# Second pass over the experts: units stored and streamed in eight orders in turn

### What is the reference?

```python
def peer_ffn(xn, w_pq, sub_keys1, sub_keys2, expert_down, expert_up):   # 256 tokens, D = 1024, 128 x 128 experts
    ...                                                # product keys choose 16 experts for each of 8 heads
    g = jax.nn.softmax(top_s, axis=-1)
    u = expert_down[eidx]
    a = jax.nn.gelu(jnp.einsum('thkd,td->thk', u, xb), approximate=False)
    coef = (g * a.astype(jnp.float32)).astype(xb.dtype)
    return jnp.einsum('thk,thkd->td', coef, expert_up[eidx])

def reference(...):
    x = first_block(...)       # mixer, cross attention, then h = h + peer_ffn(...) and a norm
    return second_block(x, ...)  # two more mixers and two dense ffns
```

### What does the change do?

The order of the 1024 numbers in each stored unit of `expert_up` is changed, by one of eight permutations in turn (unit c takes way c % 8, the last two units way 0), and the matmuls of the second pass walk over the unit with an access pattern that undoes it. So the sums in PSUM are the same numbers as before.

- way 0: as before.
- way 1: the 512 columns are read backwards.
- way 2: read forwards, but written backwards into the PSUM bank.
- way 3: the halves are interleaved, so each reads every second word (step 8 bytes).
- ways 4, 5, 6: `p (b a) -> p a b` with b = 32, 16 and 2: each word read lies 16, 32 or 256 words (64, 128 or 1024 bytes) from the one before, 32, 16 or 2 of them in a row, and then the walk begins again one word further.
- way 7: blocks of 16 words in reverse order, forwards within each.

The permutation is applied when the inputs are packed, before the launch. Loads, splits (ScalarE and VectorE walk over the stored unit in order), the count of matmuls and their sizes, and all waits are as they were.

```diff
+WAYS = 8
+def way_of(c):
+    return c % WAYS if c < P - 2 else 0
+
+def streamed(x, way, half):
+    if way == 3:
+        return x.rearrange("p (t h) -> p t h", h=2)[:, :, half]
+    x = x[:, half * 512:(half + 1) * 512]
+    if way in (1,):
+        return x[:, ::-1]
+    if way in (4, 5, 6):
+        return x.rearrange("p (b a) -> p a b", b={4: 32, 5: 16, 6: 2}[way])
+    if way == 7:
+        return x.rearrange("p (a b) -> p a b", b=16)[:, ::-1, :]
+    return x
...
-                out, cs = banks[2 * half + tb][:, :], slice(half * 512, (half + 1) * 512)
-                first = pe.matmul(out, c_hi, w[0][:, cs], start=(c == 0), stop=False)
-                pe.matmul(out, c_hi, w[1][:, cs], start=False, stop=False)
-                mm = pe.matmul(out, c_lo, w[0][:, cs], start=False, stop=(c == P - 1))
+                way = way_of(c)
+                out = banks[2 * half + tb][:, ::-1] if way == 2 else banks[2 * half + tb][:, :]
+                w_hi, w_lo = [streamed(x, way, half) for x in w]
+                first = pe.matmul(out, c_hi, w_hi, start=(c == 0), stop=False)
+                pe.matmul(out, c_hi, w_lo, start=False, stop=False)
+                mm = pe.matmul(out, c_lo, w_hi, start=False, stop=(c == P - 1))
...
+    up_units = np.array(g["expert_up"][0].reshape(P, P, UNIT))
+    for c in range(P):
+        unit = np.empty((P, UNIT), np.float32)
+        unit[:, stored(way_of(c))] = up_units[c]      # where the streamed walk will look for it
+        up_units[c] = unit
```

More of the change, by code:

```diff
@@ L100, with stored, streamed_np @@
 N_CONST = _c
+def way_of(c):
[11 more added lines that the diff above has]
+    return x
+def stored(way):
+    at = np.arange(1024).reshape(1, 1024)
+    places = np.zeros(1024, int)
+    for half in range(2):
+        places[half * 512:(half + 1) * 512] = streamed_np(at, way, half).reshape(-1)
+    if way == 2:
+        places = places.reshape(2, 512)[:, ::-1].reshape(-1)
+    return places
+def streamed_np(x, way, half):
+    if way == 3:
+        return x[:, half::2]
+    x = x[:, half * 512:(half + 1) * 512]
+    if way == 1:
+        return x[:, ::-1]
+    if way in (4, 5, 6):
+        return x.reshape(1, {4: 32, 5: 16, 6: 2}[way], -1).transpose(0, 2, 1)
+    if way == 7:
+        return x.reshape(1, 32, 16)[:, ::-1, :]
+    return x
 def residual_turns(stage, n, first, begun=0):
@@ L2886, in pack @@
     down_units = g["expert_down"][0].reshape(P, P, KD, P).transpose(0, 3, 2, 1).reshape(P, P, UNIT)
-    experts = np.concatenate([down_units, g["expert_up"][0].reshape(P, P, UNIT)], 0)
+    up_units = np.array(g["expert_up"][0].reshape(P, P, UNIT))
[3 more added lines that the diff above has]
+        up_units[c] = unit
+    experts = np.concatenate([down_units, up_units], 0)
     return {
```

### Where does the old version spend its time?

The page is one execution under the profiler, slowest core; times in us unless marked ns, Lnnn a source line. Parts: engine busy times, 40 slices in busy tenths (PEclk is TensorE's granted clock), DMA queues, the critical chain, the costliest instruction groups (busy, mean ns, idle before and its releaser), DMA issues.

```text
span 1656.4 us, 30352 instructions
## 1 busy us (share of the span) xinstructions
PE 1638.3 (99%) x11922; PEld 1530.8 (92%) x11922; DVE 1256.4 (76%) x1945; ACT 964.8 (58%) x1244; POOL 243.1 (15%) x333
## 2 busy tenths in 40 slices
PE   8999999999999999999999999999999999999999
PEld 8999999999999999988888888999999888899997
DVE  6875467999999777777676777887899565779974
ACT  7786565545555777655555454786645357565542
POOL 0000000003757677310110100000000000100000
PEclk9999999999999999999999999999999999999999
DMA  8445354766555566777777776633555544345553
GB/s 307 153 153 178 105 180 140 232 228 213 188 182 190 195 204 205 270 239 242 243 242 243 239 241 226 225 129 134 197 192 191 201 163 146 128 157 203 201 190 116
DMA packets 73805, 323.41 MB, mean 195 GB/s; under 512 B 8663, under 2 KB 9047, under 8 KB 55744
## 3 DMA queue, kind: packets, MB, share of 16 engines
q1 hardware_dynamic: 58736, 285.18, 50.5%
q0 software_dynamic: 5568, 19.38, 3.8%
q10 hardware_dynamic: 9360, 16.92, 2.7%
HBM read 303.62 MB, written 17.83 MB: 194 GB/s over the span
## 4 chain that ended last, share of the span: by engine, by line
PE 86%; DVE 10%; ACT 2%; DMA 1%; issue 1%; ACTq 0%; SPq 0%; DVEq 0%
PE bank L647 15%; PE bank L649 15%; PE bank L648 15%; PE bank L1048 7%; PE bank L1049 7%; PE bank L1050 7%; PE bank L980 4%; PE bank L983 4%; PE bank L984 4%; DVE lo_u L2382 3%; DVE oh L2395 2%; PE bank L992 1%; DVE pos L2279 1%; PE bank L634 1%; DVE wlo L1997 1%
## 5 line engine op out<-in xcount | busy, mean ns | idle before, releaser
L1649 ACT ACTIVATE hi_u<-raw_u 128x1024 fp32r<-128x1024 f32 x256 | 272.0, 1063 | 250.9 <-PE bank L1048 161.0
L1997 DVE TENSOR_TENSOR wlo<-raw,whi 128x2048 fp32r<-128x2048 f32 (+1 forms) x141 | 314.7, 2232 | 100.8 <-PE bank L647 79.5
L1413 ACT ACTIVATE whi<-raw 128x2048 fp32r<-128x2048 f32 x137 | 263.2, 1921 | 72.8 <-PE bank L647 69.7
L980 PE MATMUL bank<-xh,hi_u 128*128 128x256 f32 x1024 | 290.6, 284 | 2.8 <-DVE lo_u L2382 2.3
L983 PE MATMUL bank<-xl,hi_u 128*128 128x256 f32 x1024 | 285.3, 279 | 0.0
L984 PE MATMUL bank<-xh,lo_u 128*128 128x256 f32 x1024 | 285.2, 279 | 0.0
L2382 DVE TENSOR_TENSOR lo_u<-raw_u,hi_u 128x1024 fp32r<-128x1024 f32 x192 | 238.1, 1240 | 43.5 <-PE bank L980 33.2
L647 PE MATMUL bank<-nh,whi 128*128 128x256 f32 x904 | 251.8, 279 | 0.4 <-DVE wlo L1997 0.4
L649 PE MATMUL bank<-nh,wlo 128*128 128x256 f32 x904 | 250.4, 277 | 0.0
L648 PE MATMUL bank<-nl,whi 128*128 128x256 f32 x904 | 250.4, 277 | 0.0
L1048 PE MATMUL bank<-hi_u,chi 128*128 128x512 f32 x512 | 199.5, 390 | 0.3 <-DVE lo_up L2382 0.3
(11 more groups left out here) (440 smaller groups left out, 3464.4 us busy)
## 6 DMA issues: line engine op xcount, KB each, us to landing
raw<-in_weights SPq DMA_DIRECT2D x138, 1024.0 KB, 4.8
raw_u<-in_experts SPq DMA_DIRECT2D x256, 512.0 KB, 4.2
aside<-a_out ACTq DMA_DIRECT2D x64, 256.0 KB, 3.5
a_in<-aside POOLq DMA_DIRECT2D x64, 256.0 KB, 3.7
const<-in_const SPq DMA_DIRECT2D x1, 1409.0 KB, 9.2
const<-in_const POOLq DMA_DIRECT2D x1, 1409.0 KB, 8.0
h<-in_x SPq DMA_DIRECT2D x2, 512.0 KB, 5.0
raw<-in_weights SPq DMA_DIRECT2D x2, 512.0 KB, 7.8
```

Source lines behind the costliest of these rows:

```text
L980: mm = pe.matmul(out, w[0][:, kp], xh[:, k, :], start=(k == 0), stop=False)
L1413: a(A(whi[:, n % HIGH, :], raw[:, n % RAW, :], ACT.Copy), S("weights_hi"))
L1649: a(A(hi_u[:, u % HIGH_U, :], raw_u[:, u % RAW_U, :], ACT.Copy), S("unit_high"))
L1997: v(V.tensor_tensor(wlo[:, n % LOW, place], raw[:, n % RAW, place], whi[:, n % HIGH, place].bitcast(F32), ALU.subtract), S("weights_split" ...
```

### What were the times without the change?

| what | value |
|---|---|
| time, median of 2 runs | 1658.96 us (1656.34 to 1661.58) |
| profiled execution, span | 1656.4 us |
| TensorE matmul busy | 1638.3 us, 99% of the span |
| VectorE busy | 1256.4 us, 76% |
| ScalarE busy | 964.8 us, 58% |
| second pass, first and last start of its matmuls | 685.8 and 1034.7 us |
| granted TensorE clock, all 40 slices | 9 (tenths; 9 is 90% or more) |

### Faster or slower?

Change in run time: +7.4%.

The changed kernel takes 1781.38 us, median of 2 runs (1779.95 to 1782.81), against 1658.96 us: a ratio of 1.0742, 95% interval 1.0694 to 1.0791, so 7.4% slower. The profiled execution's span is 1777.7 us, 121.3 us above the 1656.4 us of before.

What follows compares the result with a forecast made beforehand. The prediction took TensorE alone to bound the second pass. Ways 4, 5 and 6 (47 units, 128 us) at half rate add 128 us: 1659 + 128 = 1787 us, with 1654 to 1885 us for 8 times in 10.

Steps and rivals of the forecast that it cites:

- TensorE alone sets the end of the second pass: Second pass: only TensorE decides (waits 0.3 us), so a matmul's gain or loss per column reaches the end in full.
- A scattered walk over the moving words halves the rate: Second-pass matmuls: jumps at every word halve TensorE's rate of a word per 0.44 ns, adding 128 us over 47 units.
- Its term for these two walks: Ways 4 and 5 in the second pass, 16 units each: half rate, part of the 128 us for 47 units.
- Which walks count as scattered: Second pass: ways 4, 5 and 6 jump 64 to 1024 bytes and cost; ways 0, 1, 3 and 7 expected free.
- A term of 15 x 2.72 = 41 us: Way 6 in the second pass, 15 units: half rate expected, part of the 128 us for 47 units.
- The sum of 1787 us: Whole kernel: 1659 us before plus 128 us for ways 4, 5 and 6 at half rate.
- Nothing can shorten a 227 ns step by much: Second-pass matmuls, 227 ns each: reordering can hardly speed them up; faster by over 2% got 0.01.
- The rival that nothing would change: TensorE's moving-word reads: memory serves any word at the same rate whatever the step, time stays 1659 us; chance 0.37.

### Why was the prediction right in its sum, and wrong in two of its terms?

**TensorE alone sets the end of the second pass: right.** Before the change it waited 0.3 us in the pass. After it VectorE and ScalarE had the same busy time within 0.2 us, TensorE had 122.4 us more and the span 121.3 us more. A matmul's extra time went to the end in full.

**A scattered walk over the moving words halves the rate: right.** A unit's 12 matmuls went from 2.72 us to 5.21 us with a step of 16 or 32 words, and the prediction had 5.44. Its term for these two walks, 32 units, was 87 us, and they cost 166.6 - 87.0 = 79.6 us more.

**Which walks count as scattered: wrong twice, and the errors cancelled.** The prediction put the cost on every walk that jumps 64 bytes or more at each word (steps of 16, 32 and 256 words: 47 units, 128 us), and none on the one with a step of two words, since its neighbours are within 8 bytes. Measured, the step of two words was the costliest of the eight ways, 5.42 us a unit, or 86.7 - 16 x 2.72 = 43.2 us over its 16 units. The walk 0, 256, 1, 257, ..., which jumps 1 KB at every word, took 2.61 us, less than the plain order. A term of 15 x 2.72 = 41 us that should have been nothing stood in for one of 43 us that was left out. The sum of 1787 us lies 6 us from the measured 1781 us only because of that, which is luck.

**"Nothing can shorten a 227 ns step by much": nearly right.** With the walk 0, 256, 1, 257, ... in 126 units a step took 216 ns, and the kernel 1640.8 us, 0.9906 times the kernel before.

**The main cause.** The three walks with steps of 2, 16 and 32 words, 48 units, took 253.3 us instead of 130.6. With these three alone put back to the plain order the kernel took 1657.9 us, 1.0008 times (0.9998 to 1.0017) the 1656.6 us of the kernel before, measured beside it. They are the cause of the loss.

**What makes a walk slow.** Two further kernels, each with seven other walks in turn, were timed in the same way, by the starts of each unit's matmuls. It is not the length of the jump (0, 256, 1, 257 is as fast as any walk timed), not its being odd or even (a step of 3 words costs what a step of 2 does), and not how many words of a line are used within a short time. The walks tried fit one rule. Call 16 bytes (four words) from a 16-byte boundary a line, and take the stream's words at even positions and those at odd positions as two streams. If each of them takes at least two words in a row from a 16-byte line, TensorE runs at about full rate (2.59 to 2.96 us a unit). If each word of such a stream comes from another line than the one before it, and the line isn't soon come back to, the rate is half or a little less (5.2 to 5.9 us).

| walk | even positions | hits in a row in a line | us a unit |
|---|---|---|---|
| 0, 1, 2, 3 | 0, 2, 4, 6 | 2 | 2.72 |
| 0, 256, 1, 257 or 0, 16, 1, 17 | 0, 1, 2, 3 | 4 | 2.59 |
| 0, 4, 1, 5, 8, 12, 9, 13 | 0, 1, 8, 9 | 2 | 2.76 |
| 0, 1, 4, 5, 8, 9, 12, 13 | 0, 4, 8, 12 | 1 | 5.43 |
| 0, 1, 32, 33, 64, 65 | 0, 32, 64 | 1 | 5.27 |
| 0, 2, 4, 6 | 0, 4, 8 | 1 | 5.42 |
| 0, 3, 6, 9 | 0, 6, 12, 18 | 1 | 5.42 |
| four words, hop 32, from a boundary: 0, 1, 2, 3, 32 | 0, 2, 32, 34 | 2 | 2.96 |
| the same from 8 bytes behind one: 2, 3, 4, 5, 34 | 2, 4, 34, 36 | 1 | 5.27 |
| 0, 16, 32, 48, 1 | 0, 32, 1, 33 | 1, line back at once | 3.25 |
| 0, 2, 4, 6, 1, 3, 5, 7 | 0, 4, 1, 5 | 1, line back at once | 4.07 |

The third and fourth rows are the test: the same words and the same lines, the order of two exchanged. That this comes from two fetchers that each hold a line is a reading of the times; no view of the profile shows such a part. No walk was run in which one of the two streams has two hits in a row and the other has one, and all walks were float32 words in matmuls of 512 columns.

The Trainium skill, "SBUF — State Buffer", in the note on SBUF cachelines under "Door 1: The DMA port swizzle", says that lines are 16 bytes, that at least two hits on a line are needed to hide the latency, and that strides up to 4 fp32 words are free. The traces agree on the line (runs of four words cost 2.96 us a unit from its boundary and 5.27 us from 8 bytes behind) and on two hits, but only when they are counted at every second position. A step of two words has two hits on each line and ran at half rate, and there the measurement decides. The Trainium skill, "Advanced Engine Details and Errata", section "PSUM Cachelines", says that any access to PSUM that isn't contiguous slows matmuls. Writing a bank backwards took 2.73 us a unit against 2.72, so for a backward write the measurement says otherwise; no run here wrote PSUM with a larger step.

**The rival that nothing would change** got 0.37, from ScalarE reading PSUM with a step of 128 words in 599 ns where the plain read took 591. It fell with the 5.21 to 5.42 us of the three walks. The row didn't bear on them: it is another engine and another memory, at 591 ns for 512 columns where TensorE takes 227 (0.38 of the rate, which the prediction called about a third), and it walks only four words in a row at that step before it begins again one word further. TensorE's own walk of that shape, 0, 256, 512, 768, 1, ..., cost 3.41 us a unit, a quarter more and not double. Which of these differences hid the cost no run separates.

### What carries over to other kernels?

Where TensorE is the bound, look at the order of the moving words: a float32 operand read with a step of two words already halves the rate, and so do pairs of words with a hop. Keep the innermost walk at step one in long runs (runs of four words with hops, from a 16-byte boundary, cost 2.96 us a unit against 2.72, and 5.27 off the boundary), or interleave exactly two runs that each advance by one word (2.59). When several access patterns run in turn, time each by the starts of its matmuls: the mean of the group (478 ns) tells nothing of them.

### What did the runs show of the hardware that I had not expected?

- Two interleaved runs (0, 256, 1, 257, ...) stream faster than one: 2.59 us for 12 matmuls of 512 columns against 2.72, so 216 ns each against 227. Used in all 126 units it gave 1640.8 us, 0.9906 times (0.9889 to 0.9922) the kernel before. It was the same at 64 bytes between the runs as at 1 KB (2.59 us a unit both). Why it is faster stays open.
- The penalty has steps between: where the even positions alternate between two lines, four runs interleaved (four hits on each line in turn) cost 3.25 to 3.41 us, and the walks with only two hits on each (0, 2, 4, 6, 1, 3, 5, 7 and 0, 1, 256, 257) 4.07 and 4.08 us. Among the slow walks, eight words in a row at a step of 64 words 5.91 us, more than 32 in a row at a step of 16 words (5.21 us). The rule above doesn't give these sizes, and their cause stays open.
- Backwards costs little: 2.81 us a unit read backwards, and the same for blocks of 16 words in reverse order; 2.73 us written backwards.
